# Inverse softmax denominators through a VectorE turn and a DRAM round trip instead of TensorE products, with the output scaling one pair later

## What was changed

- `spread_sums` and `widen` remain for the last pair of each attention only. In the other pairs VectorE, after the second reciprocal, drains and turns the tile of inverses (128x32, in 32x32 blocks) into `inv_turned`. ScalarE's queue stores it to DRAM (`store_inverses`), and later loads the eight rows back, each broadcast to 64 partitions, into `wide` (`load_inverses`), which `scaled_gate` reads instead of PSUM.
- `scaled_gate(i-1)` and `output(i-1)` run in pair i, after the reductions of `order[1]` and before the third copy. Before, `output(i-1)` was the first of pair i and `scaled_gate(i)` followed the third copy of pair i.
- ScalarE makes the high part of output i-1 (`high`) at the end of its pair's program; GpSimd makes the low part after the masks and the weight split.
- Semaphores follow: `transposes(i, 1)` waits for ScalarE's last copy of pair i-1, and `values` for both copies of ScalarE. Two forget-gate semaphores become one, and `rowinv` is cleared once at the start.

```diff
@@ -195,7 +196,8 @@
         spacer = place("spacer", [P, 8])
         negmax = place("negmax", [P, 2, NB])
         rowsum = place("rowsum", [P, 2, NB])
-        rowinv = place("rowinv", [P, 2, NB])
+        rowinv = place("rowinv", [P, 32])
+        inv_turned = place("inv_turned", [P, 32])
         sel = place("sel", [P, MH, P], F32R)
         ph = cursor[0]
         room = 229344 - ph
...
@@ -637,24 +641,42 @@
             def widen(i):
 
                 act.wait_ge(a["sum_read"], 2 * i + 2)
-                act.activation(a["wide"][:].rearrange("p b (e d) -> p b e d", e=2),
-                               rowinv[:].rearrange("p e b -> p b e").unsqueeze(3).broadcast_to([P, NB, 2, 64]), ACT.Copy).then_inc(a["pt_act"], 1)
+                act.wait_ge(a["scaled_ready"], i)
+                act.activation(a["wide"][:].rearrange("p (b e d) -> p b e d", e=2, b=NB),
+                               rowinv[:, 0:2 * NB].rearrange("p (e b) -> p b e", e=2).unsqueeze(3).broadcast_to([P, NB, 2, 64]), ACT.Copy).then_inc(a["pt_act"], 1)
+
+            def store_inverses(i):
+
+                act.wait_ge(a["sum_read"], 2 * i + 2)
+                act.dma_start(inv_d[a["moved0"] + i].rearrange("c (q j) -> q c j", q=4), inv_turned[:]).then_inc(inv_stored, 16)
+
+            def load_inverses(i):
+
+                act.wait_ge(inv_stored, 16 * (a["moved0"] + i + 1))
+                if i:
+                    act.wait_ge(a["scaled_ready"], i)
+                act.dma_start(a["wide"][:], inv_d[a["moved0"] + i, 0:2 * NB].rearrange("(e b) n -> e (b n)", e=2).unsqueeze(1)
+                              .broadcast_to([2, 64, T])).then_inc(inv_spread, 16)
 
             if a is dx:
                 exps(0, a["first_order"])
             for i in range(a["pairs"]):
                 more = i + 1 < a["pairs"]
                 copy(i, 0)
-                if i:
-                    high(i - 1)
                 if more:
                     exps(i + 1, a["order"][0])
                 copy(i, 1)
-                widen(i)
+                if more:
+                    store_inverses(i)
+                else:
+                    widen(i)
                 beside(i)
                 if more:
                     exps(i + 1, a["order"][1])
                     exps(i + 1, a["order"][2])
+                    load_inverses(i)
+                if i:
+                    high(i - 1)
             high(a["pairs"] - 1)
 
         def warm_products(pe, dst, n=WARM):
...
@@ -699,9 +721,9 @@
                         pe.wait_ge(a["pt_dve"], 3 * i + n // 2)
                 elif n == 1:
                     if i:
-                        pe.wait_ge(a["scaled_ready"], i)
+                        pe.wait_ge(a["pt_act"], 2 * i)
                 else:
-                    pe.wait_ge(a["pt_act"], 3 * i + 1)
+                    pe.wait_ge(a["pt_act"], 2 * i + 1)
                 for e, s in T_PARTS[n]:
                     for b in range(s, NB):
                         last = pe.transpose(out[:, c:c + P], buffer_of(a["p"], i)[e][:, OFF[b] + s * P:OFF[b] + (s + 1) * P], ident[:])
...
@@ -710,13 +732,14 @@
 
             def spread_sums(i):
 
-                pe.wait_ge(a["pt_act"], 3 * i + 3)
+                pe.wait_ge(a["pt_act"], 2 * i + 3)
                 for b in range(NB):
-                    last = pe.transpose(aux[:, 1, b * P:(b + 1) * P], a["wide"][:, b, :], ident[:])
-                last.then_inc(a["r_ps"], 1)
+                    last = pe.transpose(aux[:, 1, b * P:(b + 1) * P], a["wide"][:, b * P:(b + 1) * P], ident[:])
+                last.then_inc(spread_ps, 1)
 
             def values(i):
                 pe.wait_ge(a["pt_dve"], 3 * i + 2)
+                pe.wait_ge(a["pt_act"], 2 * i + 2)
                 if i:
                     pe.wait_ge(t_ready, CH[a["chunk"]] + i)
                 for s in (0, 1, 3, 2):
...
@@ -753,7 +776,8 @@
                 else:
                     fill(1)
                 transposes(i, 4)
-                spread_sums(i)
+                if not more:
+                    spread_sums(i)
                 values(i)
 
         def attention_dve(dve, a, beside=lambda i: None):
...
@@ -772,7 +796,13 @@
             def copy(i, e):
                 dve.wait_ge(a["t_ps"], 5 * i + 2 * e + 1)
                 dve.tensor_copy(a["pT"][:, e, 0:T], aux[:, 0, :]).then_inc(a["pt_dve"], 1)
-                dve.reciprocal(rowinv[:, e, :], rowsum[:, e, :]).then_inc(a["sum_read"], 1)
+                ins = dve.reciprocal(rowinv[:, NB * e:NB * (e + 1)], rowsum[:, e, :])
+                if e and i + 1 < a["pairs"]:
+                    dve.drain()
+                    if a["moved0"] + i:
+                        dve.wait_ge(inv_stored, 16 * (a["moved0"] + i))
+                    ins = dve.transpose(inv_turned[:], rowinv[:])
+                ins.then_inc(a["sum_read"], 1)
 
             def copy_both(i):
                 dve.wait_ge(a["t_ps"], 5 * i + 5)
...
@@ -780,8 +810,15 @@
 
             def scaled_gate(i):
 
-                dve.wait_ge(a["r_ps"], i + 1)
-                dve.tensor_tensor(a["scaled"][:], aux[:, 1, :], a["gate"][:, i, :], ALU.mult).then_inc(a["scaled_ready"], 1)
+                if i:
+                    dve.wait_ge(t_ready, CH[a["chunk"]] + i)
+                if i + 1 < a["pairs"]:
+                    dve.wait_ge(inv_spread, 16 * (a["moved0"] + i + 1))
+                    src = a["wide"][:]
+                else:
+                    dve.wait_ge(spread_ps, a["spreads"])
+                    src = aux[:, 1, :]
+                dve.tensor_tensor(a["scaled"][:], src, a["gate"][:, i, :], ALU.mult).then_inc(a["scaled_ready"], 1)
 
             def output(i):
...
@@ -794,19 +831,20 @@
             soft(0, a["first_order"])
             for i in range(a["pairs"]):
                 more = i + 1 < a["pairs"]
-                if i:
-                    output(i - 1)
                 copy(i, 0)
                 if more:
                     soft(i + 1, a["order"][0])
                 copy(i, 1)
                 if more:
                     soft(i + 1, a["order"][1])
+                if i:
+                    scaled_gate(i - 1)
+                    output(i - 1)
                 copy_both(i)
-                scaled_gate(i)
                 if more:
                     soft(i + 1, a["order"][2])
                 beside(i)
+            scaled_gate(a["pairs"] - 1)
             output(a["pairs"] - 1)
 
         def free_tmp_of(eng, c):
...
@@ -1538,12 +1576,12 @@
             lead(pool, "gate", split_lo, first_masks, None, unroll=True)
             fox_masks(pool, fx, 1)
             for i in range(fx["pairs"]):
-                if i:
-                    lo_chunks("og", 1, og_hi, og_lo, i - 1)
                 if i + 2 < fx["pairs"]:
                     fox_masks(pool, fx, i + 2)
                 if i < 4:
                     split_lo(pool, S["fox_out"], 0, 0, slice(i, i + 1))
+                if i:
+                    lo_chunks("og", 1, og_hi, og_lo, i - 1)
             lo_chunks("og", 1, og_hi, og_lo, DC - 1)
             output_stage(2, "fox_out", "gu1", "h3", 4)
             lead(pool, "gu1", split_lo, gu_epilogue, "down1", started=True)
```

More of the change, by code:

```diff
@@ L145, in build_program @@
         K = 1024
+        inv_d = nc.dram_tensor("inv_d", (NH // 2 + AH // 2, 32, P), F32, kind="Internal").ap()
         ring_at = cursor[0]
@@ L237, in build_program @@
             "pT": place("fox_pT", [P, 2, 1280], at=h_at + 20 * K), "scaled": place("fox_scaled", [P, T], at=h_at + 30 * K),
-            "wide": place("fox_wide", [P, NB, P], at=ph + 94 * K),
+            "wide": place("fox_wide", [P, T], at=ph + 94 * K),
             "gate": gate,
@@ L278, in build_program @@
             "pT": place("dsa_pT", [P, 2, 1280], at=h_at), "scaled": place("dsa_scaled", [P, T], at=ph + 31 * K),
-            "wide": place("dsa_wide", [P, NB, P], at=ph + 8 * K),
+            "wide": place("dsa_wide", [P, T], at=ph + 8 * K),
             "gate": az, "mask": dmask,
@@ L324, in build_program @@
             "r_read", "mix_ps", "mix_read", "hsq_ready", "hs_ps", "hstd"))
-        kq_ready, sw_zero, sw_split_hi, sw_split, f_ps, f_read = (sem(n) for n in (
-            "kq_ready", "sw_zero", "sw_split_hi", "sw_split", "f_ps", "f_read"))
+        kq_ready, sw_zero, sw_split_hi, sw_split, f_sums, inv_stored, inv_spread, spread_ps = (sem(n) for n in (
+            "kq_ready", "sw_zero", "sw_split_hi", "sw_split", "f_sums", "inv_stored", "inv_spread", "spread_ps"))
         ls_abs, ls_log, fox_d_ready = (sem(n) for n in (
@@ L350, in build_program @@
             a["rb_in"] = [sem(f"{kind}_rb_in{n}") for n in range(2)]
-            for n in ("mb_ready", "s_ps", "lg_ready", "e_ready", "t_ps", "pt_act", "pt_dve", "r_ps", "scaled_ready", "o_ps", "sum_read"):
+            for n in ("mb_ready", "s_ps", "lg_ready", "e_ready", "t_ps", "pt_act", "pt_dve", "scaled_ready", "o_ps", "sum_read"):
                 a[n] = sem(f"{kind}_{n}")
```

(15 more changed lines are left out.)

## The computation

```python
def fox_attention(q, k, v, dcum):          # 16 heads of 64, 512 tokens, causal
    ...
        logits = jnp.einsum('bhqd,bhkd->bhqk', qi, k).astype(jnp.float32) * scale
        logits = logits + di[..., :, None] - dcum[..., None, :]
        logits = jnp.where(kpos[None, :] <= qpos[:, None], logits, -jnp.inf)
        p = jax.nn.softmax(logits, axis=-1)
        return jnp.einsum('bhqk,bhkd->bhqd', p.astype(v.dtype), v)
...
    o = fox_attention(q, k, v, dcum).transpose(0, 2, 1, 3).reshape(B, S, D_MODEL)
    return (o * gate) @ w_o
...
def dsa_attention(q, k, v, iq, ik, iw, rel_bias):   # 8 heads of 64, keys picked by an indexer
    ...
        probs = jax.nn.softmax(logits, axis=-1).astype(v.dtype)
        return jnp.einsum('bthk,btkhd->bthd', probs, v_sel)
```

## The kernel as it stood

| what | value |
|---|---|
| median of 3 runs | 1922.61 us (1921.4 to 1923.33) |
| the profiled execution's own time, and its span | 1920.68 us, 1919.0 us |
| busy TensorE / VectorE / ScalarE / GpSimd, share of the span | 98% / 41% / 38% / 50% |
| granted TensorE clock, mean of the span | 0.997 |
| 939 to 948 us (FoX): busy TensorE / VectorE / ScalarE | 9.00 / 8.04 / 8.61 of 9.00 us |
| 1765 to 1774 us (sparse): busy TensorE / VectorE / ScalarE | 9.00 / 7.51 / 7.15 of 9.00 us |
| 915 to 985 us: load of 256 KB of mask rows, issue to landing, median | 6.3 us |
| 1757 to 1774 us: DMA traffic | 0 GB/s |

### One profiled run, no edit

One profiled execution on the slowest core, in us unless ns is written; L12 is line 12 of the kernel. 1 busy time (PEld: TensorE's weight loads), 2 busy tenths in 40 slices (PEclk: granted clock), 3 DMA queues, 4 the chain that ended last, 5 costly groups with the idle time before them and its releaser, 6 DMA issues. The chain is left out here.

```text
span 1919.0 us, 26969 instructions
## 1 busy us (share of the span) xinstructions
PE 1880.6 (98%) x10366; PEld 1583.1 (82%) x10366; DVE 786.4 (41%) x1395; ACT 731.9 (38%) x1201; POOL 959.1 (50%) x552
## 2 busy tenths in 40 slices
PE   7999999999999999999999999999999999999998
PEld 4998888888888878978578888888886988876998
DVE  5666543544344235545744101010146871227223
ACT  4324324422221245455846222222254332458235
POOL 2535653555554445475533555554353444557652
PEclk9999999999999999999999999999999999999999
DMA  9555543566656422225522333333232344321232
GB/s 353 163 169 163 169 157 103 180 183 188 194 177 211 140 88 79 80 89 144 159 69 78 99 96 92 96 99 96 80 97 66 90 104 106 88 83 39 69 105 93
DMA packets 222678, 236.71 MB, mean 123 GB/s; under 512 B 15248, under 2 KB 182968, under 8 KB 222312
## 3 DMA queue, kind: packets, MB, share of 16 engines
q1 hardware_dynamic: 217744, 219.31, 37.6%
q10 hardware_dynamic: 4824, 15.88, 2.5%
HBM read 232.36 MB, written 2.79 MB: 123 GB/s over the span
## 5 line engine op out<-in xcount | busy, mean ns | idle before, releaser
L862 POOL TENSOR_TENSOR w_lo<-raw,w_hi 128x1024 fp32r<-128x1024 f32 (+1 forms) x296 | 722.1, 2452 | 493.7 <-ACT w_hi L855 478.8
L1600 PE MATMUL acc<-hh,w_hi 128*128 128x512 f32 (+1 forms) x1472 | 552.4, 375 | 8.8 <-POOL w_lo L862 4.5
L1600 PE MATMUL acc<-hh,w_lo 128*128 128x512 f32 (+1 forms) x1472 | 546.3, 371 | 0.0
L1600 PE MATMUL acc<-hl,w_hi 128*128 128x512 f32 (+1 forms) x1472 | 546.0, 371 | 0.0
L855 ACT ACTIVATE w_hi<-raw 128x1024 fp32r<-128x1024 f32 (+1 forms) x292 | 304.2, 1052 | 404.2 <-DMA raw<-in_ffn_w_down 156.5
L1600 PEld LDWEIGHTS acc<-hh,w_hi 128*128 128x128 f32 x1472 | 277.4, 188 | 66.6 <-issue 16.6
L1600 PEld LDWEIGHTS acc<-hh,w_lo 128*128 128x128 f32 x1472 | 277.4, 188 | 48.2
L1600 PEld LDWEIGHTS acc<-hl,w_hi 128*128 128x128 f32 x1472 | 277.6, 189 | 46.0 <-issue 0.2
L2190 DVE SCALAR_TENSOR_TENSOR ada_wide<-ada_raw,c_act,ada_wide 128x1024 f32<-128x1024 f32 x84 | 153.6, 1829 | 147.0 <-DMA ada_raw<-in_ada_w 116.8
L1600 PE MATMUL acc<-w_hi,hh 128*128 128x256 f32 x672 | 192.0, 286 | 0.0
L1600 PE MATMUL acc<-w_hi,hl 128*128 128x256 f32 x672 | 190.3, 283 | 0.0
(11 more groups left out here) (564 smaller groups left out, 2816.4 us busy)
## 6 DMA issues: line engine op xcount, KB each, us to landing
raw<-in_ffn_w_gu SPq DMA_DIRECT2D x176, 256.0 KB, 3.2
raw<-in_w_in SPq DMA_DIRECT2D x52, 512.0 KB, 3.6
ada_raw<-in_ada_w SPq DMA_DIRECT2D x50, 512.0 KB, 6.3
raw<-in_ffn_w_down SPq DMA_DIRECT2D x44, 512.0 KB, 3.6
raw<-in_a_w_in SPq DMA_DIRECT2D x32, 512.0 KB, 3.6
ada_raw<-in_ada_w ACTq DMA_DIRECT2D x30, 512.0 KB, 5.3
raw<-in_a_w_out SPq DMA_DIRECT2D x16, 512.0 KB, 3.6
ada_raw<-in_kv_ada_w SPq DMA_DIRECT2D x16, 512.0 KB, 5.4
```

What stands on the lines that cost most here:

```text
L862: eng.tensor_tensor(w_lo[:, s, part, :], raw[:, s, part, :], w_hi[:, s, part, :].bitcast(F32), ALU.subtract).then_inc(w_split, 1)
L1600: ins = pe.matmul(out, w, x, start=first and n == 0, stop=last and n == len(pairs) - 1, skip_group_check=check)
```

## A guess before measuring

TensorE was taken to bound the attention and the rest. Losses of 0.9 us for each of six FoX pairs and 2.5 us for sparse attention, less 0.5 us, made about 7.5 us: 1930 us, range 1920 to 1939; slower 0.71.

## On the chip

Slower: a run takes 2.8% more time than it did.

The changed kernel took 1976.13 us (median of 4 runs, 1974.17 to 1978.64) against 1922.01 us for the kernel before beside it: ratio 1.0283, 95% interval 1.0271 to 1.0296. It is 54 us slower. I had forecast slower, but by 7.5 us, and the time lies far outside my range.

What follows compares the result with a forecast made beforehand.

Steps and rivals of the forecast that it cites:

- the value products wait for the moved output: FoX pairs: output behind the next pair's reductions starts value products about 1.3 us later; pair about 9.3 us instead of 7.94.
- The sparse attention: Loss forecast for the sparse attention from the new order: 2.5 us.
- its term: Loss forecast for FoX: 0.9 us for each of six pairs, less 0.5 us for the first pair.
- the other side: VectorE catches up, output comes before TensorE needs it, the spread products' 5.3 us come off: 1917.3 us; faster given 0.12.
- the price of the load: Broadcast load sharing DMA engines with the row loads: an unspecified "something" within the 0.9 us per FoX pair.

## Review

### Why the prediction was right in sign and wrong in size

**The main cause.** The inverses' trip to DRAM and back costs 38.8 of the 54 us: with the store and the load left out, the kernel took 1937.37 us instead of 1976.13. The largest single piece is the form of the load. As one transfer whose outermost dimension is the two heads it ran on two of sixteen DMA engines (share 0.13, 51 GB/s, 7.0 us from issue to use with the DMA otherwise idle, 10 to 15 us beside the mask rows of FoX). Written as two transfers of 64 partitions each, and nothing else changed, it brought the kernel to 1951.74 us, 24.4 us less.

**The four parts**, each the difference of two timed kernels. They form one chain of kernels, so their sum is the whole by construction; in another order of steps the single parts could differ:

| part | us |
|---|---|
| one-piece load instead of two transfers | 24.39 |
| the trip that is left, with the split load | 14.37 |
| the rest of the new order (the two multiplications in their new place, the drain and the turn, the moved high and low parts), the four products that spread the inverses already taken off | 9.77 |
| other tiles 224 bytes higher in SBUF | 5.95 |
| sum (1976.13 - 1921.65) | 54.48 |

**Right: the value products wait for the moved output.** I said that VectorE's two multiplications behind the second group of reductions would make a pair take 9.3 us instead of 7.94, although the 0.53 us of the four products that spread the inverses go. With the store and the load left out, the steady FoX pairs took 9.31 us, with TensorE waiting 1.74 us for the output in each. I had put this at 7.5 us for the whole kernel, part of it hidden by late mask rows and a little of it for the load; it cost 9.8. The sparse attention was the term that was too small: 2.5 us forecast, 4.4 measured between the profile of that kernel and of the kernel before with its tiles shifted. FoX came out near its term, 4.9 forecast and 5.4 measured. The 9.8 us also hold the drain, the turn and the moved high and low parts; no run takes them apart.

**Right that the other side would not come.** VectorE catching up would have given 1917 us. Even without any transfer the value products stood 1.74 us for its output multiplication in the steady pairs.

**The step that failed: the price of the load.** The prediction counted "something for a broadcast load that shares the DMA engines with the row loads" within 0.9 us per FoX pair. By its own numbers, a pair of 9.3 us against an average of 8.70 before, that left about 0.3 us per pair, some 2 us in all. The trip was 38.8 us, for two reasons, both of which could be read from the change:

- I gave the load no flight of its own and did not read the shape of the transfer. The nearest row was that of the mask rows, 6.3 us for the same 256 KB, but they are broadcast to 128 partitions in one dimension, and the load has an outermost dimension of two. On two engines it holds up others too. With the one-piece load made but not read by anyone the kernel still took 1964.53 us, 27.2 us above the one without transfers, some 4.5 us of them by a wait that this experiment added. There a 16 KB store needed about 12 us, ScalarE stood for it, and TensorE stood 10.5 us for ScalarE's copies.
- I did not follow the load around the loop. Its issue stands on ScalarE behind the last exponentials of the pair; those need maxima that VectorE takes behind the output multiplication; and that output needs the load before. So a pair cannot be shorter than the flight and the work to the next issue together: 10.1 us of flight and 3.5 us to the next issue made a pair of 13.57 us. With the load split in two it was 9.0 and 3.3 us in the longest pair, 12.28 us. With the split transfers still made and VectorE's wait for them taken away, 11.1 of their 14.4 us went.

**Not in the sum at all: the layout.** The tile of inverses grew and a second one was added, which moved all the tiles behind them up by 224 bytes. The kernel before with nothing but this shift took 1927.6 us against 1921.65, 6.0 us more; slower products with the moved tiles account for it. That is most of what I had forecast for the whole change, from a line that the prediction did not mention.

**Also not in the sum: the clock.** After waits of 9 to 11 us in the changed kernel TensorE came back at a granted clock of 0.50, the 1.2 GHz level, and the value products took 4.5 us instead of 2.37. With the split load they took 4.34 us after a wait of 4.70 us. Such waits thus cost more than their own length. The lower clock is not the transfers' alone: without any transfer one FoX pair had value products of 4.07 us, after a wait of 2.29 us, and a granted clock of 0.50. No run separates the clock; it is part of the numbers above.

### What to carry to other kernels

Read the access pattern of a new transfer before pricing it by another of the same size: count the engines that its outermost dimension allows, and check the DMA share in a window where it runs alone. Then follow the path from its landing back to its next issue; when the issue waits for something that the landing releases, the flight is part of the period, however early the load seems to be issued. And when a tile grows, compare the durations of untouched products before and after, since neighbours move.

### What the runs showed of the hardware that I had not expected

- A transfer's outermost dimension of two held it to two DMA engines: share 0.13 and 49 to 51 GB/s; split into two transfers of 64 partitions each, 0.48 and up to 178 GB/s. With the one-piece load left unread, a 16 KB store issued behind it on the same queue took about 12 us; with the split load it took 6.9 us at most.
- Some TensorE products depend on where their operands lie in SBUF: 224 bytes higher, the 512-wide products with `act_hi` went from a median of 389 to 396 ns, while the 256-wide products with `mix_hi` went from 283 to 280 ns, in the shifted kernel before as in the changed one. Why was not tried.
- The gate multiplication, with both operands now in SBUF, took between 0.69 and 2.44 us in the changed kernel; with one in PSUM it had taken 0.68 to 0.69. The slowest ran beside GpSimd multiplications (start us, us, from the timeline of the changed kernel):

```profile
1803.78 7.93 POOL L1618 TENSOR_TENSOR hm<-hm,m_stat 128x1024 f32<-128x1024 f32 x4 [0.15 <-issue]
...
1807.51 2.44 DVE L821 TENSOR_TENSOR dsa_scaled<-dsa_wide,az 128x512 f32<-128x512 f32 x1 [1.20 <-DMA dsa_wide<-inv_d]
```

The Trainium skill, SBUF — State Buffer, section SBUF: two separate sides, says that a VectorE instruction with two SBUF inputs and a GpSimd instruction that reads SBUF take turns at one pair of ports, the loser standing for the whole of the other. The trace agrees (2.44 us beside these multiplications, 0.69 us where GpSimd was idle, 0.70 to 1.00 us beside its short mask additions), and no run isolates it.

- After TensorE had waited 9.05 us its granted clock was 0.50. Windows of TensorE in the changed kernel (busy us, granted clock, DMA share, GB/s):

```profile
1004.00:1006.00 2.00, 0.40 (x2) 0.50 0.00 0
1006.00:1008.00 2.00, 2.00 (x7) 0.50 0.03 8
1008.00:1010.00 2.00, 2.00 (x12) 0.50 0.09 31
1010.00:1012.00 2.00, 2.00 (x16) 0.71 0.13 51
1012.00:1014.00 2.00, 2.00 (x18) 1.00 0.12 48
```

The value products started at 1005.60, and the clock was back at its upper level in the window from 1012.
